# Projecting the second 256-row block ahead of the main loop in a streaming-encoder layer

## The chip, the cores and the metric

The kernel runs on the 8 cores of one Trainium2 chip. Every core runs the same program on its own rows. The metric is the device time of the slowest core, in microseconds (us).

## The reference

One inference step of a one-layer encoder. For each row x of 1024 values:

```
h = rms_norm(x)                        # over 1024, times norm_g
u, g_pool, v_a, v_b, g_conv = split(h @ w_in, 5)     # w_in 1024 x 2560, each part 512
pooled   = (window means of u over 2, 4, 8, 16 rows) - u, then a 128x128 mix per group, times pool_scale
pool_out = silu(g_pool) * pooled
v = v_a * sigmoid(v_b)
c = depthwise causal convolution of v, 31 taps, plus bias
c = silu(layer_norm(c)) @ pw_w + pw_b
conv_out = silu(g_conv) * c
y = x + concat(pool_out, conv_out) @ w_out           # w_out 1024 x 1024
return rms_norm(y), and the last 15 rows of u and 30 rows of v of each stream
```

There are 4 prompt streams of 4096 rows and 16 running streams of 16 rows with cached history.

## The kernel before, in words

**Tiling.** Each core takes half a prompt stream (2048 rows) and two running streams (32 rows). The work is nine positions, i = 0 to 8. Position 0 is small: the 32 rows of the running streams, and 32 rows before the core's half as history. Positions 1 to 8 are 256 rows each (NT). Activations are kept transposed, features on partitions.

**Stages of a position.** `stageI_pre` (L336) normalises: squares on ACT (L347), a power on POOL (L355), the scaled rows HG on DVE (L359). `stageI_pe` (L363) transposes HG on TensorE (L376), and ACT copies to HT (L381). `stageP` (L387) is the combined projection: 20 output tiles of 8 accumulating matmuls (L404), in five segments `sg` of four tiles, each segment with its own 512 columns of w_in: v_b, v_a, u, g_pool, g_conv. ACT takes tanh (L417), copies u (L453) and takes silu of the gates (SGP L459, SGC L465); DVE forms V (L433). At its tail POOL copies the last columns of U and V to the buffers of the next position (L476, L478). `replicate_v` (L308) sends V into the layout that the convolution reads, VR, by 16 DMAs issued on POOL's queue (L321); there is one VR for all positions (and VRH for position 0). `stagePOOL` (L499) makes the window means on DVE. `stageCONV` (L574) runs 128 small matmuls on VR (L595; for position 0 on VRH, L589); ACT evicts each of four tiles (L603, L606, L609) and TensorE sums the statistics in STP (L580); it also holds the pool mix (`stagePM`, L566, L569). `stageLN_a`, `_b`, `_c` are the layer norm, with a power on POOL (L640), transposes on TensorE (L653) and the activation LNO on ACT (L668). `stagePW` (L679, L683) is the pointwise matrix, `stageOUT` the output matrix (L703) on WOUT, the residual (L706), the last norm (L715, L719, L723, L727) and the stores on SP's queue (L731, L735). `state_out` transposes and stores the state rows (L741 to L746).

**Order.** Every engine works through its instructions in the order of the calls; semaphores are derived from named tiles. The prologue loads the five column blocks of w_in on POOL's queue, normalises and transposes positions 0 and 1, normalises position 2, and then alternates the projections of positions 0 and 1, one segment of each at a time, so that both go along as the blocks of w_in arrive. Then come the convolution and the layer norm of position 0, and only after those, in POOL's order behind the power L640 of position 0, the two DMAs that load w_out into WOUT (L251 in `load_wout`). The main loop, in iteration i, holds: the load of x(i+2) on SP's queue (L331, for i = 1 and later), P(i+1) (for i = 1 and later), LN_c(i), POOL(i+1), PW(i), I_pre(i+2) (for i = 1 and later), CONV(i+1), LN_a(i+1), I_pe(i+2), OUT(i), LN_b(i+1). Iteration 0 also writes the state rows of the running streams.

Buffers that the change touches: one HT for all positions from 1 on (and a small HTH for position 0), two each of U, V, SGP, SGC by i % 2 (position 0 shares SGP0 and SGC0 with position 2), four TH tiles in turn. Five PSUM tiles (GEN) go round among transposes, projection, convolution and mixes.

Of the kernel before, what the change touches and what calls it, by code (L numbers as in the profile page):

```python
# [12 lines left out]
NT = 256  # L13
# [115 lines left out]
def build_program():  # L129
# [27 lines left out]
    with ExitStack() as st:  # L157
        def sb(n, s, d):
            return st.enter_context(nc.sbuf_tensor(n, list(s), d))
# [35 lines left out]
        V32T = sb("V32T", (128, 4, 32), F32)  # L195
        SGP = [sb("SGP%d" % s, (128, 4, NT), F32) for s in range(2)]
        SGC = [sb("SGC%d" % s, (128, 4, NT), F32) for s in range(2)]
        TH = [sb("TH%d" % s, (128, NT), F32) for s in range(4)]
        PA = sb("PA", (128, 16 + NT), F32)
        PB = sb("PB", (128, 16 + NT), F32)  # L200
        PLS = [sb("PL%d" % s, (128, 4, NT), BF16) for s in range(2)]
# [161 lines left out]
        def stageI_pe(i):  # L363
            nsub = 1 if is_h(i) else 2
            tw = 64 if is_h(i) else 128
            for j in range(nsub):
                h = hg_of[(i, j)]
                for half in range(1 if is_h(i) else 2):
                    nk = 8 if is_h(i) else 4
                    i_ = cnt['acc'] % 5  # L370
                    cnt['acc'] += 1
                    tp = GEN[i_]
                    tpk = "GEN%d" % i_
                    for kk in range(nk):
                        k = half * nk + kk
                        S.op('pe', lambda e, k=k, kk=kk, h=h, tp=tp: e.matmul(  # L376
                            tp[:, kk * tw:(kk + 1) * tw], lhsT=HG[h][0:tw, k * 128:(k + 1) * 128],
                            rhs=IDB[0:tw, 0:tw], start=True, stop=True),
                            reads=['HG%d' % h, 'IDB'], writes=[tpk])
                    hts = HTH if is_h(i) else HT  # L380
                    S.op('act', lambda e, tp=tp, j=j, half=half, nk=nk, hts=hts: e.activation(  # L381
                        out=hts[:, half * nk:(half + 1) * nk, j * tw:(j + 1) * tw], in_=r3(tp[:, 0:nk * tw], nk),
                        func=AF.Copy), reads=[tpk], writes=['HTH'] if is_h(i) else ['HTj%d_%d' % (j, half)])

        th_of = {}

        def stageP(i, rep=True, segs=(0, 1, 2, 3, 4), tail=True):  # L387
            n = 64 if is_h(i) else NT
            s2 = i % 2
            sn = (i + 1) % 2  # L390
            htk = ['HTH'] if is_h(i) else ['HTj0_0', 'HTj0_1', 'HTj1_0', 'HTj1_1']
            hts = HTH if is_h(i) else HT
            last = (i == NPOS - 1)
            th_cur = th_of.setdefault(i, {})
            if tuple(segs) == (0, 1, 2):
# [5 lines left out]
            for m in order:  # L401
# [5 lines left out]
                if 12 <= m < 16:  # L407
                    c = m - 12
                    if is_h(i):
                        t = 'H%d' % c  # L410
                        tht = THH[:, c, :]
                    else:
                        t = cnt['th'] % 4
                        cnt['th'] += 1
                        tht = TH[t]
                    th_cur[c] = (t, tht)
# [27 lines left out]
                elif m < 4:  # L444
                    if is_h(i):
                        S.op('act', lambda e, acc=acc, m=m: e.activation(
                            out=US[:, m, :, 16:32], in_=r3(acc[:, 0:32], 2), func=AF.Copy),
                            reads=[acck], writes=['USn%d' % m])
                        S.op('act', lambda e, acc=acc, m=m: e.activation(
                            out=U[sn][:, m, 0:16], in_=acc[:, 48:64], func=AF.Copy),  # L450
                            reads=[acck], writes=['U%dm' % sn])
                    else:
                        S.op('act', lambda e, acc=acc, m=m: e.activation(  # L453
                            out=U[s2][:, m, 16:16 + NT], in_=acc, func=AF.Copy),
                            reads=[acck], writes=['U%dc%d' % (s2, m)])
                elif m < 8:
                    mm_ = m - 4
                    nn = 32 if is_h(i) else NT
                    S.op('act', lambda e, acc=acc, mm_=mm_, nn=nn: e.activation(  # L459
                        out=SGP[s2][:, mm_, 0:nn], in_=acc[:, 0:nn], func=AF.Silu),  # L460
                        reads=[acck], writes=['SGP%d_%d' % (s2, mm_)])
                else:
                    mm_ = m - 16
                    nn = 32 if is_h(i) else NT
                    S.op('act', lambda e, acc=acc, mm_=mm_, nn=nn: e.activation(  # L465
                        out=SGC[s2][:, mm_, 0:nn], in_=acc[:, 0:nn], func=AF.Silu),
                        reads=[acck], writes=['SGC%d_%d' % (s2, mm_)])
# [93 lines left out]
        def stagePM(i):  # L561
            s2 = i % 2
            n = 32 if is_h(i) else NT
            for m in range(4):
                acc, acck = acc_tile()
                S.op('pe', lambda e, acc=acc, m=m: e.matmul(  # L566
                    acc[:, 0:n], lhsT=PMW[:, m, :], rhs=PLS[s2][:, m, 0:n], start=True, stop=True),
                    reads=['PMW', 'PL%d_%d' % (s2, m)], writes=[acck])
                S.op('dve', lambda e, acc=acc, m=m: e.scalar_tensor_tensor(  # L569
                    out=MIXP[s2][:, m, 0:n], in0=acc[:, 0:n], scalar=PP[:, m:m + 1], in1=SGP[s2][:, m, 0:n],  # L570
                    op0=ALU.mult, op1=ALU.mult), reads=[acck, 'PP', 'SGP%d_%d' % (s2, m)],
                    writes=['MIXP%d_%d' % (s2, m)])

        def stageCONV(i):  # L574
# [98 lines left out]
        def stagePW(i):  # L673
            s2 = i % 2
            n = 32 if is_h(i) else NT
            for m2 in range(4):
                acc, acck = acc_tile()
                for c in range(4):
# [3 lines left out]
                        reads=['PWW', 'LNO%d' % c], writes=[acck])  # L682
                S.op('dve', lambda e, acc=acc, m2=m2: e.scalar_tensor_tensor(  # L683
                    out=MIXC[:, m2, 0:n], in0=acc[:, 0:n], scalar=PP[:, 16 + m2:17 + m2],
                    in1=SGC[s2][:, m2, 0:n], op0=ALU.add, op1=ALU.mult),
                    reads=[acck, 'PP', 'SGC%d_%d' % (s2, m2)], writes=['MIXC%d' % m2])

        out_subs = {}

# [219 lines left out]
```

How the kernel before makes its waits and increments, by code:

```python
    def emit(self, stack):  # L60
# [43 lines left out]
        sems = {}  # L104
        for st in cnt:
            nm = ('d_' + st[1]) if isinstance(st, tuple) else ('e_' + st)
            sems[st] = stack.enter_context(nc.semaphore(nm))
        nwait = 0
        for i, o in enumerate(ops):
            e = engs[o['eng']]
            ws = list(o['waits'])
            attach = ws.pop() if (ws and o['fn'] is not None) else None
            for d in ws:
                e.wait_ge(sems[ops[d]['stream']], val[d])
                nwait += 1
            if o['fn'] is None:
                continue
            ins = o['fn'](e)
            if attach is not None:
                ins._wait_ge(sems[ops[attach]['stream']], val[attach])
            st = o['stream']
            if isinstance(st, tuple):
                ins.then_inc(sems[st], 16)
            elif i in signal:
                ins.then_inc(sems[st], 1)
        return dict(n_ops=len(ops), n_waits=nwait, n_signal=len(signal))
```

## Time and profile before

| what | value |
|---|---|
| median of 2 runs | 370.33 us (364.23 and 376.43) |
| the profiled execution, its own time | 363.19 us |
| its span, slowest core (core 3) | 362.1 us |
| spans of the eight cores | 351.0 to 362.1 us |
| busy share on core 3 | TensorE 81%, DVE 55%, ACT 46%, POOL 35% |
| chain that ended last, by engine | TensorE 52%, DMA 18%, POOL 11%, ACT 9%, DVE 4% |

The span runs from the first to the last instruction of a core; the profiled execution's own time is 1.1 us longer. In the rows below, a time at the start of a row counts from the start of the span, the next number is the duration, and the square brackets give how long the engine sat idle before it and what released it. PE is TensorE, PEclk its granted clock as a share of full speed. "x32" is a run of 32 instructions merged in one row.

### The profile page before, as it was taken

Reading aid. Unit: us, or ns where it says so; the run is one execution under the profiler, and the core shown is the slowest. Engines: PE = TensorE matmul, PEld = TensorE weight load, DVE = VectorE, ACT = ScalarE, POOL = GpSimd, SP = SyncE. Lnnn points to the kernel's source line nnn. Section 1 sums busy time; section 2 is a strip of 40 time slices with the busy share of each in tenths; the row PEclk is TensorE's granted clock in tenths of the full one; section 3 lists DMA queues with packets and bytes.
Section 4 is the critical chain, followed back from the end, with each engine's and each line's share of the span. In section 5 each row is a group of like instructions: output and inputs, shape, how many; then the busy total and the mean of one; then the engine's idle time right before and its main releaser. Section 6 shows DMA issues by size and latency. Waiting matters only on the chain.

```text
span 362.1 us, 7947 instructions; the slowest of 8 cores (351.0 to 362.1 us)
## 1 busy us (share of the span) xinstructions
PE 294.8 (81%) x3265; PEld 217.6 (60%) x3265; DVE 200.8 (55%) x452; ACT 168.2 (46%) x417; POOL 127.6 (35%) x229
## 2 busy tenths in 40 slices
PE   0237793666899999899969998999899789999681
PEld 0136673332687488658845886587668666884330
DVE  1138840231286558556745677477647754865643
ACT  2253232361257526733664368437733673344412
POOL 6022991210073129113811391147124602451202
PEclk9999987598999999999999999999999999999986
DMA  6999996590171029102810390057005700430023
GB/s 102 284 241 164 168 141 123 76 142 17 37 198 41 1 118 213 27 0 118 204 34 2 125 228 3 2 176 178 2 2 188 166 2 2 160 77 3 13 103 127
DMA packets 17485, 36.26 MB, mean 100 GB/s; under 512 B 3560, under 2 KB 9704, under 8 KB 17449
## 3 DMA queue, kind: packets, MB, share of 16 engines
q0 software_dynamic: 11920, 16.85, 29.2%
q1 hardware_dynamic: 5529, 18.91, 15.2%
q8 instruction: 25, 0.41, 0.4%
q14 instruction: 11, 0.09, 0.1%
HBM read 26.10 MB, written 8.80 MB: 96 GB/s over the span
## 4 chain that ended last, share of the span: by engine, by line
PE 52%; DMA 18%; POOL 11%; ACT 9%; DVE 4%; issue 3%; SPq 1%; DVEq 0%; ACTq 0%; POOLq 0%
PE GEN L404 24%; PE OB L703 16%; POOL VR L321 7%; PE GEN L595 6%; DMA WOUT<-w_out 5%; DMA VRH<-VSB 4%; DMA XB<-xp 4%; DMA VR<-V 4%; POOL VRH L321 2%; PE STP L580 2%; ACT CO L603 2%; ACT JUNK L347 2%; PE GEN L376 2%; ACT CBS L606 2%; ACT CBS L609 2%
## 5 line engine op out<-in xcount | busy, mean ns | idle before, releaser
L404 PE MATMUL GEN<-HT,WIN 128*128 128x256 bf16 x1280 | 145.6, 275 | 3.7 <-DVE V L428 1.9
L404 PEld LDWEIGHTS GEN<-HT,WIN 128*128 128x128 bf16 x1280 | 125.5, 99 | 21.3 <-DVE V L428 2.1
L321 POOL DMA_DIRECT2D VR<-V x128 | 69.5, 552 | 39.4 <-PE GEN L404 29.7
L703 PE MATMUL OB<-WOUT,MIXC 128*128 128x512 bf16 (+1 forms) x136 | 37.2, 394 | 8.0 <-DMA WOUT<-w_out 4.9
L706 DVE TENSOR_TENSOR XB<-OB,XB 128x512 f32<-128x512 f32 (+1 forms) x34 | 23.5, 691 | 35.8 <-PE OB L703 34.2
L715 ACT ACTIVATE JUNK<-XB 128x1024 bf16<-128x1024 f32 (+1 forms) x17 | 17.9, 1055 | 52.0 <-DVE XB L706 52.0
L723 POOL TENSOR_TENSOR STAT<-STAT,NEGH 128x1 f32<-128x1 f32 (+1 forms) x17 | 17.1, 1004 | 68.6 <-DVE STAT L719 68.6
L595 PE MATMUL GEN<-VR,WS 128*32 128x256 bf16 x1024 | 34.5, 284 | 5.6 <-DMA VR<-V 4.8
L569 DVE SCALAR_TENSOR_TENSOR MIXP<-GEN,PP,SGP 128x256 bf16<-128x256 f32 (+1 forms) x36 | 14.0, 451 | 43.4 <-PE GEN L566 43.4
L640 POOL TENSOR_TENSOR LNS<-LNS,NEGH 128x1 f32<-128x1 f32 x17 | 9.1, 549 | 80.8 <-DVE LNS L638 80.8
L703 PE MATMUL OB<-WOUT,MIXP 128*128 128x512 bf16 (+1 forms) x136 | 36.5, 392 | 0.0
L595 PEld LDWEIGHTS GEN<-VR,WS 128*32 128x32 bf16 x1024 | 26.2, 99 | 12.6 <-issue 9.3
L703 PEld LDWEIGHTS OB<-WOUT,MIXC 128*128 128x128 bf16 (+1 forms) x136 | 13.6, 100 | 26.3 <-DMA WOUT<-w_out 5.4
L603 ACT ACTIVATE CO<-GEN,PP 128x256 f32<-128x256 f32 (+1 forms) x36 | 16.5, 457 | 22.8 <-PE GEN L595 17.0
L359 DVE SCALAR_TENSOR_TENSOR HG<-XB,STAT,GB 128x1024 bf16<-128x1024 f32 (+1 forms) x17 | 21.2, 1281 | 7.7 <-DMA GB<-norm_g 4.9
L727 DVE SCALAR_TENSOR_TENSOR XB<-XB,STAT,FGB 128x1024 f32<-128x1024 f32 (+1 forms) x17 | 21.8, 1280 | 4.4 <-POOL STAT L723 4.4
L417 ACT ACTIVATE TH<-GEN 128x256 f32<-128x256 f32 x32 | 11.9, 378 | 24.7 <-PE GEN L404 24.7
L683 DVE SCALAR_TENSOR_TENSOR MIXC<-GEN,PP,SGC 128x256 bf16<-128x256 f32 (+1 forms) x36 | 14.9, 456 | 14.1 <-PE GEN L679 14.1
L703 PEld LDWEIGHTS OB<-WOUT,MIXP 128*128 128x128 bf16 (+1 forms) x136 | 13.4, 101 | 15.1 <-issue 2.3
L453 ACT ACTIVATE U<-GEN 128x256 f32<-128x256 f32 x32 | 12.3, 384 | 21.9 <-PE GEN L404 21.9
L355 POOL TENSOR_TENSOR STAT<-STAT,NEGH 128x1 f32<-128x1 f32 (+1 forms) x17 | 10.2, 607 | 33.7 <-DVE STAT L351 33.7
L668 ACT ACTIVATE LNO<-CO,PP 128x256 bf16<-128x256 f32 (+1 forms) x36 | 17.9, 568 | 8.6 <-DVE CO L664 8.6
(93 smaller groups left out, 350.9 us busy)
## 6 DMA issues: line engine op xcount, KB each, us to landing
VR<-V POOLq DMA_DIRECT2D x128, 66.0 KB, 4.6
XB<-xp SPq DMA_DIRECT2D x8, 1024.0 KB, 6.9
yp<-XB SPq DMA_DIRECT2D x16, 512.0 KB, 2.7
WIN<-w_in POOLq DMA_DIRECT2D x5, 1024.0 KB, 34.4
WOUT<-w_out POOLq DMA_DIRECT2D x2, 1024.0 KB, 13.7
GB<-norm_g SPq DMA_DIRECT2D x1, 512.0 KB, 10.8
FGB<-final_g SPq DMA_DIRECT2D x1, 512.0 KB, 20.4
PWW<-pw_w POOLq DMA_DIRECT2D x1, 512.0 KB, 24.7
```

The source lines that it names most:

```text
L321: S.op('pool', lambda e, src=src, dst=dst: e.dma_start(out=dst, in_=src), reads=rk, writes=[wk], dma=ch, batch=i)
L359: S.op('dve', lambda e, xt=xt, rs=rs, h=h: e.scalar_tensor_tensor(out=HG[h][0:npart, :], in0=xt, scalar=rs[0:npart, :], in1=GB[0:npart, :] ...
L404: S.op('pe', lambda e, k=k, m=m, acc=acc: e.matmul(acc[:, 0:n], lhsT=WIN[:, k, m * 128:(m + 1) * 128], rhs=hts[:, k, 0:n], start=(k == 0), ...
L595: S.op('pe', lambda e, cv=cv, j=j, r=r, q=q: e.matmul(cv[32 * q:32 * q + 32, :], lhsT=WS[:, j, r, :], rhs=VR[:, j, 1 + r:1 + r + NT], star ...
L603: S.op('act', lambda e, cv=cv, c=c: e.activation(out=CO[:, c, 0:n], in_=cv[:, 0:n], func=AF.Identity, bias=PP[:, 4 + c:5 + c], scale=1.0), ...
L668: S.op('act', lambda e, c=c: e.activation(out=LNO[:, c, 0:n], in_=CO[:, c, 0:n], func=AF.Silu, scale=PP[:, 8 + c:9 + c], bias=PP[:, 12 + c ...
L683: S.op('dve', lambda e, acc=acc, m2=m2: e.scalar_tensor_tensor(out=MIXC[:, m2, 0:n], in0=acc[:, 0:n], scalar=PP[:, 16 + m2:17 + m2], in1=S ...
L703: S.op('pe', lambda e, o=o, lh=lh, e_=e_, nh=nh: e.matmul(o[0:tw, :], lhsT=lh, rhs=WOUT[:, e_, nh * 512:(nh + 1) * 512], start=(e_ == 0), ...
L706: S.op('dve', lambda e, o=o, j=j, nh=nh: e.tensor_tensor(out=XB[s3][0:tw, j, nh * 512:(nh + 1) * 512], in0=o[0:tw, :], in1=XB[s3][0:tw, j, ...
L715: S.op('act', lambda e, yt=yt, ss=ss, jt=jt: e.activation(out=jt[0:tw, :], in_=yt, func=AF.Square, scale=1.0 / 32.0, accum_out=ss[0:tw, :] ...
L723: S.op('pool', lambda e, ss=ss, rs=rs: e.tensor_tensor(out=rs[0:tw, :], in0=ss[0:tw, :], in1=NEGH[0:tw, 0:1], op=ALU.pow), reads=[ssk, 'NE ...
L727: S.op('dve', lambda e, yt=yt, rs=rs: e.scalar_tensor_tensor(out=yt, in0=yt, scalar=rs[0:tw, :], in1=FGB[0:tw, :], op0=ALU.mult, op1=ALU.m ...
```

## The change

Position 2 is projected in the prologue. Its transposes go to a buffer of their own, HT2, and are placed right after those of position 1, ahead of all projection. In the alternating loop each segment of position 1 is followed by the same segment of position 2; its tail copies follow its last segment. Position 0 gets its own small gate buffers (SGPH, SGCH), so that position 2 can write SGP0 and SGC0 early, and there are eight TH tiles in place of four. In the main loop, P(2) and I_pe(2) are gone; in iteration 1, `replicate_v(2)` now stands by itself at the start of the iteration, after the load of x(3), since the single VR is read by CONV(1) until iteration 0 has issued it. POOL(2) stays in iteration 1. No arithmetic is added or removed.

```diff
+        HT2 = sb("HT2", (128, 8, NT), BF16)
+        SGPH = sb("SGPH", (128, 4, 32), F32)
+        SGCH = sb("SGCH", (128, 4, 32), F32)
...
-        TH = [sb("TH%d" % s, (128, NT), F32) for s in range(4)]
+        TH = [sb("TH%d" % s, (128, NT), F32) for s in range(8)]
...
+        def ht_of(i):
+            if is_h(i):
+                return HTH, ['HTH'], 'HTH'
+            if i == 2:
+                return HT2, ['HT2j0_0', 'HT2j0_1', 'HT2j1_0', 'HT2j1_1'], 'HT2'
+            return HT, ['HTj0_0', 'HTj0_1', 'HTj1_0', 'HTj1_1'], 'HT'
+
+        def sgp_of(i):
+            return (SGPH, 'SGPH') if is_h(i) else (SGP[i % 2], 'SGP%d' % (i % 2))
+
+        def sgc_of(i):
+            return (SGCH, 'SGCH') if is_h(i) else (SGC[i % 2], 'SGC%d' % (i % 2))
...
         stageI_pe(1)
         stageI_pre(2)
+        stageI_pe(2)
         load_misc_weights_a()
...
             if sg == 2:
                 stagePOOL(1)
+            stageP(2, rep=False, segs=(sg,), tail=(sg == 4))
         stageCONV(0)
...
-            if i + 1 < NPOS and i >= 1:
+            if i == 1:
+                replicate_v(2)
+            if i + 1 < NPOS and i >= 2:
                 stageP(i + 1, segs=(0, 1, 2), tail=False)
             if i >= 1 and i != NPOS - 1:
                 stageLN_c(i)
+            if i + 1 < NPOS and i >= 2:
+                stageP(i + 1, segs=(3, 4), tail=True)
             if i + 1 < NPOS and i >= 1:
-                stageP(i + 1, segs=(3, 4), tail=True)
                 stagePOOL(i + 1)
             stagePW(i)
...
-            if i + 2 < NPOS:
+            if i + 2 < NPOS and i + 2 > 2:
                 stageI_pe(i + 2)
```

## Rows read from the trace of the kernel before

**Rows 1.** The chain of waits, core 3: start, duration, what the chain went through.

```profile
67.00 16.90 DMA WOUT<-w_out
```

**Rows 2.** Timeline of TensorE, core 3, from the prologue's transposes to the convolution of position 0.

```profile
24.64 1.04 PE L376 MATMUL GEN<-IDB,HG 128*128 128x128 bf16 x8 [0.62 <-DVE HG L359]
25.46 1.91 PE L404 MATMUL GEN<-HTH,WIN 128*128 128x64 bf16 x32
...
51.59 1.11 PE L404 MATMUL GEN<-HTH,WIN 128*128 128x64 bf16 x32 [0.36 <-DMA WIN<-w_in]
52.53 3.66 PE L404 MATMUL GEN<-HT,WIN 128*128 128x256 bf16 x32
61.03 0.70 PE L589 MATMUL GEN<-VRH,WS 128*32 128x32 bf16 x64 [4.85 <-DMA VRH<-VSB]
```

**Rows 3.** Timeline of DVE, core 3: the scaled rows HG of position 2.

```profile
28.69 2.48 DVE L359 SCALAR_TENSOR_TENSOR HG<-XB,STAT,GB 128x1024 bf16<-128x1024 f32 x2
```

**Rows 4.** Timeline of POOL, core 3, 36 to 111 us.

```profile
36.93 9.22 POOL L321 DMA_DIRECT2D VRH<-VSB  x16 [4.11 <-DVE VSB L471]
...
65.69 0.56 POOL L640 TENSOR_TENSOR LNS<-LNS,NEGH 128x1 f32<-128x1 f32 x1 [10.41 <-DVE LNS L638]
66.22 1.56 POOL L251 DMA_DIRECT2D WOUT<-w_out  x2
...
90.41 0.54 POOL L723 TENSOR_TENSOR STAT<-STAT,NEGH 32x1 f32<-32x1 f32 x1 [10.17 <-DVE STAT L719]
101.76 8.71 POOL L321 DMA_DIRECT2D VR<-V  x16 [10.81 <-PE GEN L404]
```

**Rows 5.** Timeline of TensorE, core 3, iterations 0 and 1 of the loop.

```profile
68.89 3.60 PE L595 MATMUL GEN<-VR,WS 128*32 128x256 bf16 x64
...
77.04 1.06 PE L376 MATMUL GEN<-IDB,HG 128*128 128x128 bf16 x16
...
87.16 1.03 PE L703 MATMUL OB<-WOUT,MIXC 128*32 128x512 bf16 x4
...
97.66 13.27 PE L404 MATMUL GEN<-HT,WIN 128*128 128x256 bf16 x120 [1.53 <-ACT TH L417]
...
112.72 1.94 PE L595 MATMUL GEN<-VR,WS 128*32 128x256 bf16 x64
115.15 0.39 PE L580 MATMUL STP<-CBS,ONES 128*128 128x512 bf16 x1 [0.49 <-ACT CBS L609]
...
119.41 1.06 PE L376 MATMUL GEN<-IDB,HG 128*128 128x128 bf16 x16
```

**Rows 6.** Timeline of SP's queue, core 3: the issue of the load of x(3).

```profile
97.83 0.40 SPq L331 DMA_DIRECT2D XB<-xp  x1
```

**Rows 7.** Timeline of ACT, core 3, iteration 1.

```profile
96.77 0.57 ACT L744 ACTIVATE STB<-OB 30x512 f32<-30x512 f32 x1
...
112.30 1.05 ACT L347 ACTIVATE JUNK<-XB 128x1024 bf16<-128x1024 f32 x1
...
113.89 0.47 ACT L603 ACTIVATE CO<-GEN,PP 128x256 f32<-128x256 f32 x1 [0.46 <-PE GEN L595]
```

**Rows 8.** One line's view: the 16 DMAs of VR(2), 95 to 125 us, core 3.

```profile
DMA to landing us min/median/max: 2.0/2.3/2.8
```

**Rows 9.** One line's view: the 16 DMAs of VR(3), 130 to 150 us, core 3.

```profile
DMA to landing us min/median/max: 3.5/4.7/6.1
```

**Rows 10.** One line's view: the load of x(3), core 3.

```profile
DMA to landing us min/median/max: 6.7/6.7/6.7
```

**Rows 11.** One line's view: the load of x(3), core 1.

```profile
DMA to landing us min/median/max: 4.8/4.8/4.8
```

**Rows 12.** One tile's view: the two DMAs of WOUT, core 0.

```profile
DMA to landing us min/median/max: 8.2/11.2/14.2
```

**Rows 13.** Windows, core 3: stretch, length, busy us of five engines, PEclk, DMA share, GB/s.

```profile
45.00:61.00 16.00, 10.83 (x128) 8.71 (x128) 4.14 (x13) 4.65 (x16) 10.28 (x21) 0.85 1.06 148
...
127.00:162.00 35.00, 33.40 (x364) 25.34 (x363) 22.86 (x48) 19.07 (x45) 13.37 (x24) 1.00 0.36 92
```

More of the change, by code:

```diff
@@ L379, in stageI_pe @@
                             reads=['HG%d' % h, 'IDB'], writes=[tpk])
-                    hts = HTH if is_h(i) else HT
+                    hts, _, hpre = ht_of(i)
                     S.op('act', lambda e, tp=tp, j=j, half=half, nk=nk, hts=hts: e.activation(
                         out=hts[:, half * nk:(half + 1) * nk, j * tw:(j + 1) * tw], in_=r3(tp[:, 0:nk * tw], nk),
-                        func=AF.Copy), reads=[tpk], writes=['HTH'] if is_h(i) else ['HTj%d_%d' % (j, half)])
+                        func=AF.Copy), reads=[tpk], writes=['HTH'] if is_h(i) else ['%sj%d_%d' % (hpre, j, half)])
         th_of = {}
@@ L390, in stageP @@
             sn = (i + 1) % 2
-            htk = ['HTH'] if is_h(i) else ['HTj0_0', 'HTj0_1', 'HTj1_0', 'HTj1_1']
-            hts = HTH if is_h(i) else HT
+            hts, htk, _ = ht_of(i)
+            sgp, sgpk = sgp_of(i)
+            sgc, sgck = sgc_of(i)
             last = (i == NPOS - 1)
@@ L412, in stageP @@
                     else:
-                        t = cnt['th'] % 4
+                        t = cnt['th'] % 8
                         cnt['th'] += 1
@@ L459, in stageP @@
                     S.op('act', lambda e, acc=acc, mm_=mm_, nn=nn: e.activation(
-                        out=SGP[s2][:, mm_, 0:nn], in_=acc[:, 0:nn], func=AF.Silu),
-                        reads=[acck], writes=['SGP%d_%d' % (s2, mm_)])
+                        out=sgp[:, mm_, 0:nn], in_=acc[:, 0:nn], func=AF.Silu),
+                        reads=[acck], writes=['%s_%d' % (sgpk, mm_)])
                 else:
@@ L465, in stageP @@
                     S.op('act', lambda e, acc=acc, mm_=mm_, nn=nn: e.activation(
-                        out=SGC[s2][:, mm_, 0:nn], in_=acc[:, 0:nn], func=AF.Silu),
-                        reads=[acck], writes=['SGC%d_%d' % (s2, mm_)])
+                        out=sgc[:, mm_, 0:nn], in_=acc[:, 0:nn], func=AF.Silu),
+                        reads=[acck], writes=['%s_%d' % (sgck, mm_)])
             if not tail:
@@ L569, in stagePM @@
                 S.op('dve', lambda e, acc=acc, m=m: e.scalar_tensor_tensor(
-                    out=MIXP[s2][:, m, 0:n], in0=acc[:, 0:n], scalar=PP[:, m:m + 1], in1=SGP[s2][:, m, 0:n],
-                    op0=ALU.mult, op1=ALU.mult), reads=[acck, 'PP', 'SGP%d_%d' % (s2, m)],
+                    out=MIXP[s2][:, m, 0:n], in0=acc[:, 0:n], scalar=PP[:, m:m + 1], in1=sgp_of(i)[0][:, m, 0:n],
+                    op0=ALU.mult, op1=ALU.mult), reads=[acck, 'PP', '%s_%d' % (sgp_of(i)[1], m)],
                     writes=['MIXP%d_%d' % (s2, m)])
@@ L684, in stagePW @@
                     out=MIXC[:, m2, 0:n], in0=acc[:, 0:n], scalar=PP[:, 16 + m2:17 + m2],
-                    in1=SGC[s2][:, m2, 0:n], op0=ALU.add, op1=ALU.mult),
-                    reads=[acck, 'PP', 'SGC%d_%d' % (s2, m2)], writes=['MIXC%d' % m2])
+                    in1=sgc_of(i)[0][:, m2, 0:n], op0=ALU.add, op1=ALU.mult),
+                    reads=[acck, 'PP', '%s_%d' % (sgc_of(i)[1], m2)], writes=['MIXC%d' % m2])
         out_subs = {}
```

## The prediction

> **What bounds the kernel now.** I read the chain of waits first, then the timelines of TensorE, POOL, ACT and SP's queue over the first 120 us, since the change touches nothing later, then the landing times of the few DMAs that this stretch waits for. All numbers are core 3's, the slowest core, unless another is named.
>
> From iteration 2 on TensorE is nearly full: 33.40 us busy of 35.00, at the full clock of 2.4 GHz [rows 13]. The first 90 us are different. The projections of positions 0 and 1 end at 52.53 + 3.66 = 56.2, and TensorE then waits 4.85 us for VRH before the convolution of position 0 starts at 61.03 [rows 2]. The power of that layer norm follows on POOL at 65.69, and behind it, in POOL's order, the load of WOUT at 66.22 [rows 4]; its second half is out from 67.00 for 16.90 us, to 83.9 [rows 1]. TensorE waits for it, and OUT(0) ends at 87.16 + 1.03 = 88.19 [rows 5]. I call this moment E. So the start of the convolution of position 0 sets, through POOL's order, the time of WOUT and so E. After E comes P(2), in two pieces of which the second runs from 97.66 for 13.27 us [rows 5], and under P(2) lie three things that have nothing to do with TensorE: the DMAs of VR(2) on POOL from 101.76 [rows 4], the load of x(3) issued at 97.83 [rows 6], and the state rows on ACT until 96.77 + 0.57 [rows 7]. CONV(2) then starts at 112.72, E + 24.5, its first statistics at 115.15, E + 27.0, and the next stage, I_pe(3), at 119.41 [rows 5]. I_pe(3) is where I close the sum: all after it is the same code in both kernels.
>
> **The change, part by part.** *Transposes of position 2.* They now stand ahead of all projection, in TensorE's order, and need HG(2), which DVE finishes at 28.69 + 2.48 = 31.17 [rows 3]. Behind the second half of position 1's transposes the projection began 25.46 − 24.64 = 0.82 us later [rows 2]; so it now begins at 31.17 + 0.82 = 32.0 in place of 25.46, 6.5 us late.
>
> *Projection in the prologue.* Position 0 takes 1.91 us for its first segment and 52.53 − 51.59 = 0.94 for each of the four others [rows 2], 5.7 in all. A wide segment is 32 matmuls; 120 take 13.27 [rows 5], so 3.54 each, and positions 1 and 2 have ten, 35.4. The sum is 41.1, so TensorE is through at 32.0 + 41.1 = 73.1. The waits for blocks of w_in are gone, since it comes to each block later than before (the last arrived by 51.59, [rows 2]). VRH no longer binds: its first DMA came 36.93 − 25.46 = 11.5 us after the first projection matmul [rows 2, 4], and one more wide segment now lies between, so it comes by 32.0 + 11.5 + 3.5 = 47.0; the 16 issues take 9.22 [rows 4], and the last landed some 15 us after its issue (61.03 − 45.6), so VRH is there by 71 at the latest. So the convolution of position 0 starts at 73.1 in place of 61.03: 12.1 us late. The 4.85 us of waiting for VRH, and the smaller waits before it, are what the moved work of 17.7 us (160 matmuls at 13.27/120) was able to fill, and the 6.5 us of new wait in front take it back.
>
> *Up to E.* The power, the two DMAs of WOUT and their flight follow at the same distance, so WOUT is there at 83.9 + 12.1 = 96.0. TensorE comes to OUT(0) 16.0 us after the start of that convolution (77.04 − 61.03, [rows 2, 5]) at 89.1 and waits longer than before; the removal of I_pe(2) there (1.06, [rows 5]) only lengthens the wait. E is 88.19 + 12.1 = 100.3. Bounds: on core 0 the second half of WOUT took 14.2 [rows 12] in place of 16.90, which gives E 2.7 us earlier; a matmul stretch behind the longer wait can start at the lower clock, and by the nearest rows, CONV(1) from 68.89 to 77.04 against CONV(2) from 112.72 to 119.41 [rows 5], 8.15 against 6.69, this costs up to 1.5. I take none of either.
>
> *After E, the cover is gone.* P(2) no longer stands between E and CONV(2). What is late next, each at its old distance from E: (a) VR(2). Its 16 DMAs now wait in POOL's queue behind the power of OUT(0), 90.41 + 0.54, which is E + 2.8 [rows 4]; nothing else on POOL waits behind them for long. They take 8.71 to issue, the last at E + 11.0, and landed in 2.0 to 2.8 us when little else was moving [rows 8], in 3.5 to 6.1 beside other transfers [rows 9]. I take 3.5, since the load of x(3) now flies beside them: CONV(2) can start at E + 14.5, with ends at E + 13.0 and E + 17.1. (b) x(3). Its issue stays behind the state stores in SP's queue, at 97.83, E + 9.6 [rows 6]; it landed in 6.7 us [rows 10], on core 1 in 4.8 [rows 11]. I take core 3's own row, as it had VR's DMAs beside it for the second half of its flight: E + 16.3. Before, ACT squared x(3) about 7 us after it had come (111.3 against 97.83 + 6.7); now the two squarings (1.05 each and a short read after each [rows 7], 2.2 together) wait for it at the head of ACT's queue, and behind them wait the evictions of CONV(2), so the first can start at E + 18.5. From eviction to statistics it is 115.15 − 113.89 = 1.26 [rows 5, 7]: E + 19.8. By way of (a) the same point would be E + 14.5 + 2.43 + at most 0.7 for a cold start, E + 17.6. So x(3) through ACT is last. (c) The state rows on ACT end at E + 9.2 [rows 7], earlier than both.
>
> The statistics stand at E + 19.8 instead of E + 27.0: 7.2 us won against 12.1 lost, net 4.9. I_pe(3) comes 119.41 − 115.15 = 4.26 later as before, near 124.4. The pooling on DVE, 14 small operations, and its tail copies on POOL have slack in both places and cost nothing; eight TH tiles and the split gate buffers only remove waits that no row on the chain shows, so I cost them at nothing.
>
> *The sum.* 363.19 + 4.9 = 368.1 us against the profiled execution (span 362.1 and 1.1 around it, which I leave alone). That execution lies 1 us under the lower of the two runs and 7 under their median of 370.33; a median that has a run like the higher one in it would lie higher by about as much.
>
> **A rule weighed.** The rows show VR's DMAs landing in 2.3 us alone and 4.7 beside others [rows 8, 9]. The Trainium skill, "DMA: Bandwidth & Descriptors", section "Queues, rings and completion order", says that each DMA engine serves its queues in turn, packet by packet; that speaks against this change, which puts x(3) and VR(2) into flight at the same moment with nothing to cover either. By that rule x(3) could take up to twice its time, which is the second rival; by core 3's row it takes 6.7, in which part of the sharing is contained.
>
> **The rivals.** *x(3) is slowed by VR(2)* (slower than 2%). Place: the first 8 us after x(3)'s issue in iteration 1. Each us above 6.7 costs one us, since ACT waits for it with CONV(2)'s evictions behind. If it is stretched as VR's DMAs were, by 4.7/2.3, it lands in 13.7 and the time is 368.1 + 7.0 = 375.1; from a flight of 9.0 us on, the kernel is over 2% slower. For it: both are in flight from E + 9.6 on. Against it: most of VR's DMAs will have landed by E + 12, and 6.7 was already measured beside some.
>
> *The clock in the long projection stretch* (slower). 41 us of dense matmuls now run on all eight cores at once. In 45 to 61 us the granted clock was 0.85 on average [rows 13]; if the stretch ran so, it would take 41.1/0.85, 7.3 us more: 375.4. For it speaks that stretch, against it that it holds two long waits, and that the clock was 1.00 where TensorE is full [rows 13]. The Trainium skill, "TensorE: Matmul & The Clock Gate", Part 1, warns that a die's clock is lowered when several of its cores run dense matmuls; the row for 127 to 162 us doesn't show it.
>
> *Both loads are quick* (no change). WOUT as on core 0 (−2.7) and x(3) as on core 1 (−1.9) leave 4.9 − 4.6 = +0.3, 363.5. For it: WOUT's flight now meets no other transfer of its own core. Against: it met few before, and all cores load it at the same time again.
>
> *P(2) is really hidden* (faster). If the prologue's waits took it whole, E stayed at 88.19 and the 7.2 us were won: 356.0. It decides from the point where the convolution of position 0 is less than 7 us late; the working above makes that 12.1, with 6.5 of it from HG(2) alone, so little speaks for it.
>
> **How the numbers follow.** The forecast, 368.1, has 0.62, its own range 365.5 to 370.5; x(3) slowed 0.12; the clock 0.07; both quick 0.15; hidden 0.04. 2% of 363.2 is 7.3 us, about what a measurement of this kernel can tell from no change, so the borders are 355.9 and 370.5. Slower: the two slower rivals, and 0.03 from the upper end of the forecast by cold matmul starts, 0.22. Faster: 0.04. Within 2%: 0.74. The range of 362.5 to 376.0 leaves out the hidden case, the lower part of the quick case, and the worst of the slow ones.
>
> **What would show it.** In the new profile: the first projection matmul near 32 and no idle time until the convolution of position 0 near 73 (this step falls if it stands below 68); WOUT's issue near 78 and OUT(0) waiting for it to 96; E near 100; VR(2)'s DMAs on POOL from 103; the squarings of x(3) on ACT with a wait for the DMA before them near 117 (if instead TensorE waits for VR with ACT idle, (a) was last); I_pe(3) near 124. From there on the iterations should match the old ones in length; if they differ by more than a microsecond in total, the forecast is wrong in a place I have not looked at.

## The result and the profile after

The changed kernel takes 368.45 us (median of 11 runs, 367.44 to 371.43), the kernel before, run beside it, 364.07 (10 runs, 360.98 to 386.21). The ratio is 1.0165, with a 95% interval of 1.0118 to 1.0212: slower, and clear of no change; whether by more than 2% the interval leaves open. The forecast was 368.1 us, which is 1.35% above its base. (Three of the ten runs before, 376.43, 383.85 and 386.21, fell in a slower state that some executions of any program on 8 cores show; the ratio leaves them out, and the median of 370.33 shown at the start held the first of them.)

The profiled execution took 371.43 us; its slowest core is core 2, with a span of 370.4. The first rows are core 3's, so that they stand beside [rows 2 and 5]. TensorE's timeline of the changed kernel, core 3:

```profile
31.29 1.01 PE L392 MATMUL GEN<-IDB,HG 128*128 128x128 bf16 x8 [0.18 <-DVE HG L375]
32.09 1.92 PE L421 MATMUL GEN<-HTH,WIN 128*128 128x64 bf16 x32
33.82 7.91 PE L421 MATMUL GEN<-HT,WIN 128*128 128x256 bf16 x64
...
66.26 7.15 PE L421 MATMUL GEN<-HT,WIN 128*128 128x256 bf16 x64
73.34 0.68 PE L606 MATMUL GEN<-VRH,WS 128*32 128x32 bf16 x64
...
95.25 1.89 PE L720 MATMUL OB<-WOUT,MIXC 128*32 128x512 bf16 x4 [4.28 <-DMA WOUT<-w_out]
...
98.64 1.82 PE L720 MATMUL OB<-WOUT,MIXC 128*32 128x512 bf16 x4
109.00 4.43 PE L696 MATMUL GEN<-LNO,PWW 128*128 128x256 bf16 x16 [5.03 <-ACT LNO L685]
116.43 2.83 PE L612 MATMUL GEN<-VR,WS 128*32 128x256 bf16 x64 [3.00 <-DMA VR<-V]
...
124.11 1.06 PE L392 MATMUL GEN<-IDB,HG 128*128 128x128 bf16 x16
```

These rows show that the prologue came out as worked: projection from 32.09 (forecast 32.0), rows without brackets, that is no idle time, until the convolution of position 0 at 73.34 (73.1), WOUT at 95.25 (96.0), E at 98.64 + 1.82 = 100.46 (100.3), I_pe(3) at 124.11 (124.4). From E on TensorE mostly stands. POOL, ACT and SP's queue of the same core tell why:

```profile
78.50 1.56 POOL L254 DMA_DIRECT2D WOUT<-w_out  x2
102.61 0.54 POOL L740 TENSOR_TENSOR STAT<-STAT,NEGH 32x1 f32<-32x1 f32 x1 [9.51 <-DVE STAT L736]
103.19 8.71 POOL L324 DMA_DIRECT2D VR<-V  x16
```

```profile
108.37 2.06 ACT L685 ACTIVATE LNO<-CO,PP 128x256 bf16<-128x256 f32 x4
115.10 1.06 ACT L363 ACTIVATE JUNK<-XB 128x1024 bf16<-128x1024 f32 x1 [4.68 <-DMA XB<-xp]
...
117.67 0.48 ACT L620 ACTIVATE CO<-GEN,PP 128x256 f32<-128x256 f32 x1 [0.38 <-PE GEN L612]
```

```profile
108.95 0.40 SPq L347 DMA_DIRECT2D XB<-xp  x1
```

WOUT is issued 12.3 us later than in [rows 4]; VR(2) follows the power of OUT(0) at once; ACT waits 4.68 us for x(3), for which nothing waited before. The first eviction of CONV(2), at 117.67, comes later than the squarings of x(3) and waits for TensorE, which had waited for VR. So far core 3. On core 2, the slowest, the chain of waits through iteration 1 goes (start, duration, through what):

```profile
104.63 0.55 POOL STAT L740
105.21 8.16 POOL VR L324 x15
113.37 8.18 DMA VR<-V
...
121.59 3.60 PE GEN L612 x32
```

and the landing times there are, first the 16 DMAs of VR(2), then the load of x(3):

```profile
DMA to landing us min/median/max: 2.0/2.5/8.2
...
DMA to landing us min/median/max: 9.6/9.6/9.6
```

Against 2.8 at most and 6.7 in [rows 8 and 10], the slowest DMA of VR(2) now takes 8.2 us and the load of x(3) 9.6. Windows of core 2 (columns as in [rows 13]), the prologue's projection and the stretch behind E:

```profile
33.00:74.00 41.00, 41.00 (x479) 36.91 (x476) 17.76 (x54) 15.73 (x53) 19.56 (x37) 1.00 0.84 122
104.00:121.00 17.00, 5.22 (x24) 2.67 (x24) 11.16 (x22) 4.91 (x11) 9.25 (x17) 0.75 0.66 145
```

41 us of projection run at the full clock without a hole. Behind E TensorE works 5.22 of 17 us, at 0.75 of the clock on average.

Four figures carry what follows, each a mean over the eight cores of one profiled execution, from TensorE's timeline of each core: the start of the convolution of position 0, E, the distance from E to I_pe(3), and the rest, from I_pe(3) to the end of the span.

| kernel | ratio to before (95%) | conv. 0 | E | E to I_pe(3) | rest |
|---|---|---|---|---|---|
| before | 1 | 61.1 | 86.7 | 31.0 | 238.9 |
| changed | 1.0165 (1.0118 to 1.0212) | 73.1 | 100.3 | 25.7 | 239.5 |
| e1_early_wout | 0.9993 (0.9947 to 1.0039) | 72.2 | 92.1 | 25.9 | 239.1 |
| e3_late_transposes | 1.0063 (1.0028 to 1.0097) | 68.7 | 95.4 | 25.7 | 239.9 |
| e4_gates_back | 0.9976 (0.9933 to 1.0019) | 65.3 | 91.7 | 25.5 | 242.0 |
| b1_before_early_wout | 0.9861 (0.9779 to 0.9942) | 61.4 | 82.0 | 30.9 | 243.4 |
| e2_early_x3 | 1.0018 (0.9984 to 1.0051) | 72.7 | 99.3 | 19.8 | 239.4 |
| e5_vr2_early | 1.0032 (0.9992 to 1.0072) | 73.3 | 100.4 | 21.3 | 239.9 |
| e6_vr2_x3_early | 1.0011 (0.9975 to 1.0047) | 72.8 | 100.1 | 19.7 | 240.0 |
| e7_all | 0.9886 (0.9824 to 0.9947) | 68.6 | 88.0 | 25.2 | 241.8 |
| e9_x3_eight_th | 0.9983 (0.9944 to 1.0022) | 73.7 | 100.5 | 19.9 | 239.3 |
| e10_best | 0.9683 (0.9607 to 0.9759) | 69.6 | 89.6 | 20.3 | 240.9 |

Before to changed: E is 13.6 us later, the distance 5.2 shorter, I_pe(3) 8.4 later on average (117.7 to 126.1). On core 3 alone E moved by only 12.3 (88.2 to 100.5). The difference lies in cores 0, 4 and 7: there the kernel before had E at 82 to 83, 5 to 8 us ahead of the others, since WOUT had landed by 79.4 to 80.4 in place of 83.9 to 85.2; in the changed kernel no core has E before 99. The ratio of 1.65% is about 6 us, less than the 8.4. One profiled execution is not the average run: the mean span of the eight cores was 356.6 in the profile of the kernel before, but 358.0 to 360.1 over the runs of that kernel that the ratios below count; the changed kernel had 365.5 in its profile and 364.3 over all its runs. The figures in the table are to be read with one or two microseconds of doubt for that.

### The profile page after: what moved, and what is told of

It reads as the page before. It is cut to its first block, busy times and chain, and to the rows that moved or that the text cites. A ratio compares the mean times of both kernels' runs of the same rounds, so it can differ in the third digit from the quotient of the medians.

```text
span 370.4 us, 7947 instructions; the slowest of 8 cores (361.1 to 370.4 us)
## 1 busy us (share of the span) xinstructions
PE 297.9 (80%) x3265; PEld 219.0 (59%) x3265; DVE 201.1 (54%) x452; ACT 169.4 (46%) x417; POOL 129.6 (35%) x229
## 4 chain that ended last, share of the span: by engine, by line
PE 61%; ACT 9%; POOL 9%; DMA 9%; issue 6%; DVE 4%; SPq 1%; DVEq 0%; ACTq 0%; POOLq 0%
PE GEN L421 32%; PE OB L720 14%; PE GEN L612 7%; POOL VR L324 7%; DMA VR<-V 5%; DMA XB<-xp 4%; PE STP L597 2%; ACT CO L620 2%; PE GEN L392 2%; ACT JUNK L363 2%; ACT CBS L623 2%; ACT CBS L626 2%; PE GEN L696 2%; POOL STAT L740 2%; SPq L263 1%
## 5 line engine op out<-in xcount | busy, mean ns | idle before, releaser
L421 PE MATMUL GEN<-HT,WIN 128*128 128x256 bf16 x1280 | 143.7, 274 | 0.4
L612 PE MATMUL GEN<-VR,WS 128*32 128x256 bf16 x1024 | 35.7, 290 | 10.0 <-DMA VR<-V 9.1
L732 ACT ACTIVATE JUNK<-XB 128x1024 bf16<-128x1024 f32 (+1 forms) x17 | 17.9, 1055 | 54.3 <-DVE XB L723 54.3
L740 POOL TENSOR_TENSOR STAT<-STAT,NEGH 128x1 f32<-128x1 f32 (+1 forms) x17 | 17.1, 1004 | 69.0 <-DVE STAT L736 69.0
L586 DVE SCALAR_TENSOR_TENSOR MIXP<-GEN,PP,SGP 128x256 bf16<-128x256 f32 x32 | 13.3, 478 | 26.8 <-PE GEN L583 26.8
L371 POOL TENSOR_TENSOR STAT<-STAT,NEGH 128x1 f32<-128x1 f32 (+1 forms) x17 | 12.2, 725 | 41.3 <-DVE STAT L367 41.3
L375 DVE SCALAR_TENSOR_TENSOR HG<-XB,STAT,GB 128x1024 bf16<-128x1024 f32 (+1 forms) x17 | 21.4, 1282 | 9.5 <-DMA GB<-norm_g 6.7
L696 PE MATMUL GEN<-LNO,PWW 128*128 128x256 bf16 (+1 forms) x144 | 19.2, 279 | 7.3 <-ACT LNO L685 6.8
L434 ACT ACTIVATE TH<-GEN 128x256 f32<-128x256 f32 x32 | 12.1, 379 | 26.8 <-PE GEN L421 26.8
L392 PE MATMUL GEN<-IDB,HG 128*128 128x128 bf16 (+1 forms) x136 | 11.0, 241 | 16.1 <-DVE HG L375 16.1
L363 ACT ACTIVATE JUNK<-XB 128x1024 bf16<-128x1024 f32 (+1 forms) x17 | 17.8, 1050 | 10.7 <-DMA XB<-xp 9.7
## 6 DMA issues: line engine op xcount, KB each, us to landing
WOUT<-w_out POOLq DMA_DIRECT2D x2, 1024.0 KB, 13.6
```

Source lines behind the costliest of these rows:

```text
L363: S.op('act', lambda e, xt=xt, ss=ss, jt=jt: e.activation(out=jt[0:npart, :], in_=xt, func=AF.Square, scale=1.0 / 32.0, accum_out=ss[0:npa ...
L375: S.op('dve', lambda e, xt=xt, rs=rs, h=h: e.scalar_tensor_tensor(out=HG[h][0:npart, :], in0=xt, scalar=rs[0:npart, :], in1=GB[0:npart, :] ...
L392: S.op('pe', lambda e, k=k, kk=kk, h=h, tp=tp: e.matmul(tp[:, kk * tw:(kk + 1) * tw], lhsT=HG[h][0:tw, k * 128:(k + 1) * 128], rhs=IDB[0:t ...
L421: S.op('pe', lambda e, k=k, m=m, acc=acc: e.matmul(acc[:, 0:n], lhsT=WIN[:, k, m * 128:(m + 1) * 128], rhs=hts[:, k, 0:n], start=(k == 0), ...
L612: S.op('pe', lambda e, cv=cv, j=j, r=r, q=q: e.matmul(cv[32 * q:32 * q + 32, :], lhsT=WS[:, j, r, :], rhs=VR[:, j, 1 + r:1 + r + NT], star ...
L696: S.op('pe', lambda e, acc=acc, c=c, m2=m2: e.matmul(acc[:, 0:n], lhsT=PWW[:, c, m2 * 128:(m2 + 1) * 128], rhs=LNO[:, c, 0:n], start=(c == ...
```

## Experiments

All but b1 are edits of the changed kernel. These runs came in three groups, each beside its own runs of the kernel before; across groups only the ratios are compared.

**Is it the late WOUT?** e1 moves one call:

```diff
+        load_wout()
         stageCONV(0)
...
-        load_wout()
         for i in range(NPOS):
```

> The changed kernel with the two DMAs of WOUT issued ahead of the convolution of position 0, so no longer behind its layer-norm power on POOL. My theory (the longer prologue delays WOUT's issue, and through it E, the end of OUT(0)): WOUT is issued near 66 instead of 78 and is there by 84, OUT(0) no longer waits, E comes near 94.5 instead of 100.5, the distance from E to I_pe(3) stays 24 to 27 us, and the time falls by about 6 us, to 362.5. Rival (the transfers of iteration 1 alone set the end, whatever E is): the time stays at 368.

Ratio 0.9993, that is 1.7% or 6.2 us faster than the changed kernel. The convolution of position 0 came at 72.2 (73.1 in the changed kernel), E fell from 100.3 to 92.1, 2.4 further than expected, and the distance stayed at 25.9. On core 3 WOUT is issued at 64.60, and TensorE goes through OUT(0) without a wait for it:

```profile
64.60 1.52 POOL L254 DMA_DIRECT2D WOUT<-w_out  x2
```

```profile
88.56 1.04 PE L720 MATMUL OB<-WOUT,MIXP 128*32 128x512 bf16 x4
89.44 1.03 PE L720 MATMUL OB<-WOUT,MIXC 128*32 128x512 bf16 x4
90.30 1.03 PE L720 MATMUL OB<-WOUT,MIXP 128*32 128x512 bf16 x4
91.16 1.03 PE L720 MATMUL OB<-WOUT,MIXC 128*32 128x512 bf16 x4
```

The path from the longer prologue through POOL's order and WOUT to E is real, and the rival (only iteration 1 counts) falls. This alone undoes the loss.

**How much does the wait for HG(2) cost?** e3:

```diff
         stageI_pre(2)
-        stageI_pe(2)
...
             stageP(1, rep=False, segs=(sg,), tail=(sg == 4))
+            if sg == 0:
+                stageI_pe(2)
```

> The changed kernel with the transposes of position 2 placed after the first segment of position 1, so that the first projection matmul doesn't wait for HG(2). My theory: the first projection matmul comes at 25.5 instead of 32, the waits for blocks of w_in come back only in small part (under 1.5 us), the convolution of position 0 starts near 67.5 instead of 73.3, E and all that follows come 5 to 6 us earlier, 362.5 to 363.5. Rival (the 6.5 us in front only move to waits for w_in): within 1 us of 368.

Ratio 1.0063, 1.0% or 3.7 us won, less than expected. The first projection matmul came at 24.8 as foreseen, but the stretch to the convolution of position 0 grew from 41.1 to 43.9, so 2.8 of the 7.2 us came back as waits, nearly twice the 1.5 allowed for; E came 4.9 earlier. So about 4 to 5 us of the wait in front were the change's own price; the remainder would have been paid in other waits.

**Does the moved work have room in iteration 1?** e4 puts the gate segments back:

```diff
-            stageP(2, rep=False, segs=(sg,), tail=(sg == 4))
+            if sg <= 2:
+                stageP(2, rep=False, segs=(sg,), tail=False)
...
-            if i + 1 < NPOS and i >= 2:
+            if i + 1 < NPOS and i >= 1:
                 stageP(i + 1, segs=(3, 4), tail=True)
```

> The changed kernel with the two gate segments (8 of 20 tiles) of position 2 put back into iteration 1; three segments stay in the prologue. My theory (from E to I_pe(3) the transfers VR(2) and x(3) set the time, TensorE stands idle there): the prologue is 7.1 us shorter, E comes 7 us earlier, the 7.1 us of gates fit into the idle time, the distance from E to I_pe(3) stays at 24 to 27 us, so the time falls by 6 to 7 us, to 361.5 to 362.5, level with the kernel before. Rival (TensorE's own work is what counts, wherever it stands): 368.

Ratio 0.9976, 1.9% or 6.9 us won, as expected. The convolution of position 0 came 7.8 us earlier, and 7.1 us of matmuls went into the stretch from E to I_pe(3) without lengthening it (25.5 against 25.7). That stretch has idle TensorE to spare. In the prologue the two gate segments cost their whole 7 us, while the other three cost nothing beyond the wait in front: with them the stretch from the first projection matmul to the convolution of position 0 is 33.9 us in e4, against 35.6 in the kernel before, which waited there.

**Was WOUT late before the change too?** b1 is the kernel before with the call moved as in e1.

> The kernel before with the two DMAs of WOUT issued ahead of the convolution of position 0. If WOUT's late issue is what sets E in the kernel before too: WOUT is issued near 55.5 and is there near 79, E comes at 82 to 83 instead of 88, and the time falls by 5 to 6 us, to 357 to 358. If the earlier flight only takes DMA time from VRH and VR(1), the convolution of position 0 starts later and less than 2 us are won.

Ratio 0.9861, 1.4% or 5.0 us faster. E fell from 86.7 to 82.0 and the distance stayed at 30.9. The convolution of position 0 did not suffer (61.4). But in the profiled execution the rest grew from 238.9 to 243.4. Where: TensorE's waits in core 3 of b1, 125 us to the end (us in total, times, longest), and below them those of the kernel before:

```profile
PE GEN L595 <- DMA VR<-V: 9.9, 5, 3.6
```

```profile
PE GEN L595 <- DMA VR<-V: 4.8, 3, 2.4
```

Over the eight cores the mean of this line is 5.8 us in b1 and 2.0 before. This profile overstates what was given back: it took 362.33 us, and the other runs that the ratio counts 357.95 to 359.51. Over all of these the mean core of b1 has a span of 355.1, against 358.4 for the kernel before beside it, so some 3.3 of the 4.7 us by which E came earlier reached the end.

**What sets the stretch behind E?** e2 gives position 0 an input buffer of its own and loads x(3) in the prologue:

```diff
+        XH = sb("XH", (64, 1024), F32)
...
-        load(XB[0][0:64, 0, :], xh_d, 'X0j0', 'ldx0')
+        load(XH[:], xh_d, 'XHj0', 'ldxh')
...
             stageP(0, segs=(sg,), tail=(sg == 1))
+            if sg == 3:
+                load_x(3, after=['SGPH_3'])
...
-            if i + 2 < NPOS and i + 2 > 2:
+            if i + 2 < NPOS and i + 2 > 3:
                 load_x(i + 2)
```

In e2, e6 and e7 the TH tiles were set back to four to make room. Position 2's first segment then overwrites the tanh of position 1 before it is read, so these three form v of position 1 with the tanh of position 2; that leaves the number and order of the instructions as they were. e9 repeats e2 with eight.

> The changed kernel with position 0 in an input buffer of its own, so that x(3) can be loaded in the prologue, after the fourth segment of position 0, near 62 us; TH tiles back to four. My theory (in iteration 1 the load of x(3) and the DMAs of VR(2) fly together and each holds the other up, on top of standing uncovered): VR(2)'s DMAs land in 2 to 3 us again instead of up to 8, CONV(2) starts at E + 13.5 instead of E + 17.6 on average, I_pe(3) at E + 21 instead of E + 25.7, and the time falls by 4 to 5 us, to 364. Rival (VR(2) is late by itself): CONV(2) stays near E + 17 and the time within 1.5 us of 368. Second rival (both only expose TensorE's order, PW(1) behind the state rows): no change either.

Ratio 1.0018, 1.5% or 5.3 us won. CONV(2) starts at E + 13.0, the distance is 19.8 on average (19.6 to 19.9 over the cores, where the changed kernel had 23.6 to 27.3), and VR's DMAs land as they did before the change; the view of tile VR, core 6, 100 to 114 us:

```profile
DMA to landing us min/median/max: 1.9/2.2/2.7
```

So VR(2) was slowed by x(3). e5 asks the other way round, by issuing VR(2) in iteration 0:

```diff
-            if i == 1:
-                replicate_v(2)
...
                 stageCONV(i + 1)
                 stageLN_a(i + 1)
+            if i == 0:
+                replicate_v(2)
```

> The changed kernel with the 16 DMAs of VR(2) issued right behind CONV(1) and its layer-norm power, in iteration 0, instead of behind the power of OUT(0). My theory: they are issued from 94 to 102 and have landed by E + 5; x(3), now alone, lands in 5 us instead of 6 to 9.6, so its squarings end near E + 15.5, the first statistics of CONV(2) stand at E + 17 instead of E + 21.4, I_pe(3) at E + 21, and the time falls by 4 to 5 us, to 364. Rival (x(3) is slow by itself in this place): its flight stays at 8 us, the statistics at E + 20, and less than 2 us are won.

Ratio 1.0032, 1.3% or 4.8 us won. x(3) landed in 4.7 to 6.3 us (5.4 on average, against 6.1 to 9.6 and 7.9), the statistics of CONV(2) stood at E + 17.3, and the distance was 21.3. Its flight on core 2, where it had been 9.6:

```profile
DMA to landing us min/median/max: 5.5/5.5/5.5
```

So x(3) was slowed by VR(2), too. Here the first eviction of CONV(2) follows the squarings of x(3) without a wait, on all cores: with VR(2) early, x(3) through ACT is last. With both out of the way:

> Both of the former at once: x(3) in the prologue and VR(2) behind CONV(1). My theory: no transfer is late any more; what is last then is ACT, whose state rows wait for a store until E + 9, then LNO, PW(1) and CONV(2) from E + 12 on, I_pe(3) at E + 19 to E + 20. The time falls by 6 us, to 362, level with the kernel before. Rival (one transfer was the whole of it): the gain is that of the larger of the two single kernels, 4 to 5 us.

Ratio 1.0011, the distance 19.7, no better than e2 alone. The rival was right about the time: once x(3) is early, VR(2) isn't late, since CONV(2) waits for PW(1) anyway. What stands there is the state rows. TensorE in e2, core 6:

```profile
103.29 1.09 PE L760 MATMUL OB<-ID,VS 128*30 128x128 f32 x8 [1.05 <-ACT STA L763]
109.46 4.34 PE L697 MATMUL GEN<-LNO,PWW 128*128 128x256 bf16 x16 [5.08 <-ACT LNO L686]
113.78 1.96 PE L613 MATMUL GEN<-VR,WS 128*32 128x256 bf16 x64
```

CONV(2) follows PW(1) without a wait, and PW(1) waits 5.08 us for LNO, which on ACT stands behind the second pair of state rows.

**All together.** e7 joins e1, e3 and e6.

> The changed kernel with everything that hurt taken away: transposes of position 2 behind the first segment of position 1, WOUT issued ahead of the convolution of position 0, VR(2) behind CONV(1), x(3) in the prologue. My theory: the first projection matmul at 25, the convolution of position 0 near 68.7, E near 88.5, I_pe(3) at E + 19.5, near 108, against 117.7 on average in the kernel before and 112.9 in the kernel before with early WOUT. With 240 to 244 us behind it the time is 350 to 354, a ratio of 0.96 to 0.98 to the kernel before. Rival (the moved projection is worth nothing even then, since TensorE only works the same sum in another order): not below 357, the level of the kernel before with early WOUT.

Ratio 0.9886, 359.96 us: my expectation of 350 to 354 failed, and the time came out at the level of b1 (0.9861), as the rival had it. E came at 88.0 as expected, but the distance was 25.2, not 19.5. POOL's timeline, core 4, shows what I had overlooked:

```profile
86.93 1.06 POOL L658 TENSOR_TENSOR LNS<-LNS,NEGH 128x1 f32<-128x1 f32 x2 [13.21 <-DVE LNS L656]
87.95 8.71 POOL L325 DMA_DIRECT2D VR<-V  x16
96.68 0.56 POOL L742 TENSOR_TENSOR STAT<-STAT,NEGH 32x1 f32<-32x1 f32 x1
```

Now that OUT(0) is early, the 16 issues stand in front of its power; the power comes at 96.68 instead of some 2 us after E, and behind it the last norm, the store, the state rows, LNO and PW(1). In e5 and e6, where WOUT was late, the issues were over in time. So VR(2) goes back behind the power. First e9, with one JUNK tile for room:

```diff
-        JUNKS = [sb("JUNK%d" % j, (128, 1024), BF16) for j in range(2)]
+        JUNKS = [sb("JUNK%d" % j, (128, 1024), BF16) for j in range(1)]
```

> x(3) in the prologue as in e2_early_x3, but with the eight TH tiles of the change, room for which comes from one JUNK tile in place of two (it is written by ACT and never read). If the number of TH tiles sets no time here, as I hold: the same stretch from E to I_pe(3) as in e2, 19.8 us, and the same time, 364 (ratio 1.00). If four tiles had saved or cost TensorE something in the alternating loop, the stretch from the first projection matmul to the convolution of position 0 differs from the 41 us of e2 and of the changed kernel.

Ratio 0.9983, distance 19.9, and 41.3 us from the first projection matmul to the convolution of position 0: the number of TH tiles sets no time that shows here. Last, e9 with e1 and e3:

> The change with three of its prices taken away: transposes of position 2 behind the first segment of position 1, WOUT issued early, x(3) in the prologue; VR(2) stays behind the power of OUT(0), since in e7_all its 16 issues held up that power and with it the state rows, LNO and PW(1). My theory: E at 88 as in e7_all, I_pe(3) at E + 19.8 as in e2_early_x3 (e7_all: E + 25.2), so at 107.8 on average, 5.4 us earlier than e7_all and 5.1 earlier than the kernel before with early WOUT. If the iterations behind it keep 242 us, 354 (ratio 0.973); if what was won is given back there as waits for VR, down to the level of e7_all, 359 (0.988).

Ratio 0.9683 (0.9607 to 0.9759), 354.43 us: 3.2% faster than the kernel before, 4.7% than the changed one, and 1.8% ahead of b1 by the two ratios. The time came out as expected by a somewhat other sum: E at 89.6 in place of 88, I_pe(3) at 109.9 in place of 107.8, the rest 240.9 in place of 242. No run loads x(3) early in the kernel before, so that the lead over b1 belongs to the moved projection is argued, not shown: nothing in that kernel waited for x(3). The prologue of e10 on core 2 shows the transposes between two wide segments and two small waits:

```profile
25.91 1.69 PE L422 MATMUL GEN<-HTH,WIN 128*128 128x64 bf16 x32
...
29.19 2.79 PE L422 MATMUL GEN<-HT,WIN 128*128 128x256 bf16 x24 [0.72 <-ACT THH L435]
31.82 1.06 PE L393 MATMUL GEN<-IDB,HG 128*128 128x128 bf16 x16
34.42 3.67 PE L422 MATMUL GEN<-HT,WIN 128*128 128x256 bf16 x32 [1.54 <-ACT HT L398]
...
69.70 0.68 PE L607 MATMUL GEN<-VRH,WS 128*32 128x32 bf16 x64
```

## Why the prediction was right and where it was wrong

*The prologue* was right to a few tenths of a microsecond on core 3, step by step: start of the projection, its length without a hole, VRH not late, WOUT moved by the same distance, E. e1 shows the causal path, e3 the part of the front wait; of that part I had priced the whole 6.5 us as the change's own, and 2 to 3 of it would have come as other waits.

*"After E, the cover is gone"* was right in kind: e4 shows the idle TensorE, e2 and e5 the two transfers. It was wrong in what comes last, and in the size. I took 3.5 us for VR(2)'s last landing and 6.7 for x(3), from rows in which the two met only in part [rows 8 and 10], and concluded that x(3) through ACT is last, with the first statistics of CONV(2) at E + 19.8. Measured over the cores: 5.8 to 8.2 for the slowest DMA of VR(2) and 6.1 to 9.6 for x(3). On all eight cores TensorE waited for VR (3.0 to 6.2 us), and ACT, done with x(3), then waited for TensorE (0.4 to 1.2 us): VR(2) is last. CONV(2) started at E + 17.6 on average in place of the E + 14.5 of path (a), and its first statistics took 3.8 us more, in place of 2.43 and "at most 0.7 for a cold start". That 0.7 had no row beside it: the first 64 matmuls take 3.60 us in CONV(1) and 1.94 in CONV(2) of [rows 5], 1.7 apart, and in the changed kernel they took 2.8 to 3.6 in CONV(2), whose granted clock was 0.67 to 0.78 over the cores, against 1.00 in the kernel before. So the statistics stood at E + 21.4, and the distance was 25.7 on average and 27.3 at worst in place of 24.1. On core 3 it was 23.6, near the forecast by luck: x(3) was quicker there than I took it (6.1), and VR(2) slower (5.8).

The rival *x(3) is slowed by VR(2)* was right that the two hold each other up: x(3) took 7.0 us or more on six of the eight cores, and 9.6 on core 2, over the 9.0 from which I had put the kernel more than 2% slower. I gave it 0.12. Its path through ACT is not the one that was last, since VR(2) was slowed as well. Item (c) stopped too early: behind the state rows ACT forms LNO and TensorE does PW(1), and by e2 CONV(2) can't start before E + 13.0 even when both transfers are out of the way.

*The one core.* My sum went by core 3, since it was the slowest. Its I_pe(3) moved by 4.7 us as forecast (119.41 to 124.11), and yet its span fell from 362.1 to 361.1, because most of its waits for VR in the later iterations went away. In the kernel before it had 4.8 us of them (shown at b1). In the changed kernel, 125 us to the end, cores 3 and 5:

```profile
PE GEN L612 <- DMA VR<-V: 0.2, 1, 0.2
```

```profile
PE GEN L612 <- DMA VR<-V: 3.6, 3, 2.5
```

On the mean core the rest matched to 0.6 us (238.9 and 239.5), as the prediction asked; on core 3 it did not, by 5.7 us. The rest varies by 4 to 5 us from core to core, and which core is slowest changes with it: in the changed kernel it is core 2, whose I_pe(3) moved by 10.8 us. That one core's sum came near the median was therefore in part luck.

*The step that failed in the verdict* is the last one, from +4.9 us to "within 2%", with 0.74 for it and 0.22 for slower. I put the resolution of a measurement at 2% of 363.2 us. The interval came out at ±0.5%, so a loss of this size is seen, and the kernel is 1.65% slower, about 6 us. My own sum said slower in all parts but the least likely, and that is how I should have put it. The sum under it was too small by two terms. 12.1 lost up to E, taken from core 3, is 13.6 on the mean core, since three cores had E far earlier before. 7.2 won behind E is 5.2, since VR(2), slowed by x(3), was last, and TensorE worked at a lower clock behind the wait for it.

*The clock rival* fell: the granted clock stayed at full, 2.4 GHz, through the 41 us of projection on the core shown, as its window says, and from 34 to 72 us it was 1.00 on all eight cores. The warning of the Trainium skill ("TensorE: Matmul & The Clock Gate", Part 1), of a lower clock under dense matmuls on several cores of a die, did not come true in this profile. *Both loads quick* fell: the second half of WOUT flew 15.7 to 17.1 us and x(3) 6.1 to 9.6. *P(2) really hidden* fell as well: WOUT's issue and E moved by the whole prologue.

*TH tiles.* I had costed eight tiles as removing waits. They are needed for another reason: in the alternating order, position 2's tanh is written before position 1's has been read. They cost no time that e9 would show.

**What stays open.** In the profiles of b1, e4 and e7, which moved I_pe(3) earlier than in the kernel that they edit, the rest was 241.8 to 243.4 against 239, with more waits for VR in the iterations behind (4.2 to 5.8 us on the mean core, against 2.0 and 2.6 in the kernels before and changed). In e1, e2 and e3, which moved it too, the rest stayed at 239.1 to 239.9, and e10, earliest of all, lies between. Taking neighbouring cores (0 and 1, 2 and 3, and so on) as pairs over the first ten profiles, the six pairs that were 5 us or more apart at I_pe(3) had rests of 237.7 to 238.8, the fifteen within 1.5 us 239.2 to 246.8. That looks as if neighbours hinder each other's transfers when in step; but a pair 4.9 us apart had 244.0, it is a correlation, and no run here separates it from other causes.

## What to carry to other kernels

In this kernel, work taken out of a stage paid only as far as that stage was short of the engine. Before moving work, list what ran under it (here 16 DMAs, a 1 MB load, the state rows and what stands behind them) and date each from the stage's start: the latest of them is what the stage will take. If two of them will now fly together, flights read from rows in which they met only in part are too short. At the place where the work goes, ask what is queued behind it on other engines; here a weight load stood behind the delayed layer norm, and moving that one call was worth as much as the change had lost. With those prices removed the kernel was 3.2% faster than before, against 1.4% for the early weight load alone in the kernel before.

## What the runs showed of the hardware

- A 1 MB load on SP's queue took 4.7 to 6.3 us without the 16 DMAs of VR beside it (e5), and 6.1 to 9.6 with them; the slowest of these 66 KB DMAs went from at most 2.8 us (before, e2) to 5.8 to 8.2. The slowing is mutual. That the engines serve their queues in turn, as the Trainium skill says ("DMA: Bandwidth & Descriptors", section "Queues, rings and completion order"), fits such a mutual slowing; no run here separates it from other ways of sharing.
- Behind the waits after E the same convolution, from its first matmul to I_pe(3), took 7.7 to 8.8 us at a granted clock of 0.67 to 0.78, against 6.7 at 1.00 in the kernel before.
- Issuing 16 DMAs on POOL takes 8.7 us in which a power of 0.5 us can't start; in e7 that cost some 5 us of the path (distance 25.2, against 20.3 in e10).
